# Second routing: gathered pairs 2 to 8 turned between expert 0's first chunks, and the first two indirect loads signalled one by one

**Profiler page.** The page is one execution under the profiler, slowest core; times in us unless marked ns, Lnnn a source line. Parts: engine busy times, 40 slices in busy tenths (PEclk is TensorE's granted clock), DMA queues, the critical chain, the costliest instruction groups (busy, mean ns, idle before and its releaser), DMA issues. The chain is left out here.

```text
span 2673.8 us, 39208 instructions
## 1 busy us (share of the span) xinstructions
PE 2481.8 (93%) x16700; PEld 1552.3 (58%) x16700; DVE 1122.2 (42%) x2162; ACT 752.6 (28%) x1546; POOL 50.6 (2%) x65
## 2 busy tenths in 40 slices
PE   8989999999899999978899999997999969988887
PEld 7856888888677778755433434344767743322223
DVE  5455633333787878786200000003466451111113
ACT  4345433333432222213111111112357531110002
POOL 0000000000000000000200000000000010000000
PEclk9989999999899999988899999998999979999999
DMA  5231322222210101025899999996240189999996
GB/s 203 107 141 77 117 92 98 95 104 97 77 50 32 50 32 50 32 111 231 309 384 401 382 392 382 397 378 253 95 158 2 64 320 423 428 428 428 427 427 261
DMA packets 57813, 570.47 MB, mean 213 GB/s; under 512 B 6783, under 2 KB 14983, under 8 KB 24744
## 3 DMA queue, kind: packets, MB, share of 16 engines
q1 hardware_dynamic: 50616, 544.37, 50.9%
q0 software_dynamic: 5584, 18.35, 2.3%
q10 hardware_dynamic: 1440, 5.24, 0.5%
HBM read 554.84 MB, written 13.11 MB: 212 GB/s over the span
## 5 line engine op out<-in xcount | busy, mean ns | idle before, releaser
L2921 PE MATMUL moe_gate<-ring,moe_xe_l 128*32 128x512 f32 (+1 forms) x1240 | 191.0, 597 | 14.1 <-DMA ring<-in_moe_gu 11.0
L3814 DVE SCALAR_TENSOR_TENSOR moe_hidden<-moe_hidden,moe_gate_rows,moe_up 128x512 f32<-128x512 f32 x31 | 23.2, 747 | 401.4 <-ACT moe_hidden L3743 401.4
L2921 PE MATMUL moe_up<-ring,moe_xe_l 128*32 128x512 f32 (+1 forms) x1240 | 189.0, 592 | 0.0
L3608 PE MATMUL experts_py_l<-ring,experts_turn_l 128*32 128x512 f32 (+1 forms) x1264 | 174.0, 606 | 12.9 <-DMA ring<-in_moe_down 10.3
L3840 DVE SCALAR_TENSOR_TENSOR residual<-experts_psc,mod,residual 128x512 f32<-128x512 f32 (+1 forms) x78 | 54.9, 708 | 306.8 <-PE experts_psc L3684 169.3
L1018 DVE TENSOR_TENSOR mlp_w_lo<-ring,mlp_w_hi 128x512 fp32r<-128x512 f32 x144 | 96.7, 688 | 97.2 <-ACT mlp_w_hi L963 97.0
L3743 ACT ACTIVATE moe_hidden<-moe_gate 128x512 f32<-128x512 f32 x31 | 18.5, 597 | 364.5 <-PE moe_up L2921 364.5
L963 ACT CAST mlp_w_hi<-ring 128x512 fp32r<-128x512 f32 x144 | 86.4, 618 | 122.2 <-PE mlp_acc L919 122.2
L3608 PEld LDWEIGHTS experts_py_l<-ring,experts_turn_l 128*32 128x32 f32 (+1 forms) x1264 | 50.4, 117 | 119.7 <-issue 94.5
L2921 PEld LDWEIGHTS moe_up<-ring,moe_xe_l 128*32 128x32 f32 (+1 forms) x1240 | 49.2, 115 | 107.2 <-issue 107.2
L2921 PEld LDWEIGHTS moe_gate<-ring,moe_xe_l 128*32 128x32 f32 (+1 forms) x1240 | 44.8, 115 | 96.8 <-issue 66.9
(11 more groups left out here) (614 smaller groups left out, 5079.9 us busy)
## 6 DMA issues: line engine op xcount, KB each, us to landing
ring<-in_moe_gu SPq DMA_DIRECT2D x91, 2048.0 KB, 11.1
ring<-in_moe_down SPq DMA_DIRECT2D x47, 2048.0 KB, 10.5
ring<-in_ada_w SPq DMA_DIRECT2D x24, 2048.0 KB, 7.7
moe_wide_early<-in_moe_gu SPq DMA_DIRECT2D x9, 2048.0 KB, 30.5
normed<-in_moe_gu SPq DMA_DIRECT2D x9, 2048.0 KB, 30.5
moe_wide_high<-in_moe_gu SPq DMA_DIRECT2D x9, 2048.0 KB, 30.5
moe_wide_low<-in_moe_gu SPq DMA_DIRECT2D x9, 2048.0 KB, 30.5
ring<-in_w_up SPq DMA_DIRECT2D x8, 2048.0 KB, 7.7
```

What stands on the lines that cost most here:

```text
L2921: last = core.nc.tensor.matmul(banks[m][at:at + n, :], xe_l[:, e, k, a:a + n], columns(2 * kk + m, FH * half, FH), start=(k == 0), stop=(k ...
L3608: last = nc.tensor.matmul(py_l[to:to + w, :], turn_l[:, c, i, a:a + w], columns(n, c, FH * half, FH), start=(f == 0), stop=(f == KD - 1), ...
```

**Timings so far.**

| what | us |
|---|---|
| median of 3 runs | 2670.44 (2670.24 to 2670.66) |
| the profiled execution, its own time | 2675.61 |
| its span in the trace | 2673.8 |

**Computes.**

```
aff = jax.nn.softmax((h @ router_w).astype(F32), axis=-1)
gate, idx = lax.top_k(jnp.swapaxes(aff, 1, 2), cap)      # cap = 64 tokens for each of 16 experts
xe = jax.vmap(lambda hb, ib: hb[ib])(h, idx)             # rows gathered for each expert
a = jnp.einsum('becd,edf->becf', xe, w_gate)
u = jnp.einsum('becd,edf->becf', xe, w_up)
ye = jnp.einsum('becf,efd->becd', jax.nn.silu(a) * u, w_down) * gate[..., None]
out = zeros(n, D).at[idx].add(ye)
```

**Modification.** Two edits in `route_stage`, both for `ctx=False` alone (with `ctx` the new expressions give what the old ones gave).

The semaphores of the indirect loads: pair 0 and pair 1 each get their own (16 each), pairs 2 and 3 share one, 4 and 5, and 6 and 7 (32 each). There are five in place of four.

TensorE's order: pair 0 is turned; then come chunk 0 of expert 0, pairs 1 and 2, chunk 1, pairs 3 and 4, chunk 2, pairs 5, 6 and 7, and chunk 3. The lists of the other engines are the same.

```diff
-        landed = [st.counter(f"route_landed{i}", 32) for i in range(len(groups) // 2)]
+        land = [j // 2 if ctx else min(j, 1 + j // 2) for j in range(len(groups))]
+        landed = [st.counter(f"route_landed{i}", 16 * land.count(i)) for i in range(land[-1] + 1)]
...
-                                                 bass.IndirectOffsetOnAxis(ap=index[:, j:j + 1], axis=0)).then_inc(landed[j // 2].handle, 16)
+                                                 bass.IndirectOffsetOnAxis(ap=index[:, j:j + 1], axis=0)).then_inc(landed[land[j]].handle, 16)
...
-                    pe.wait_ge(landed[j // 2].handle, landed[j // 2].at(32))
+                    pe.wait_ge(landed[land[j]].handle, landed[land[j]].at(16 * land.count(land[j])))
...
-                for j in range(len(groups)):
+                for j in range(len(groups) if ctx else 1):
                     gather(j)
...
                     for i in range(GU_CHUNKS):
                         first_expert(i)
+                        for j in ((1, 2), (3, 4), (5, 6, 7), ())[i]:
+                            gather(j)
```

**Effect.** About level: a run takes 0.26% more time than it did.

The changed kernel took 2677.69 us in the median of 7 runs (2674.26 to 2682.46). The kernel before took 2670.44 in 7 runs beside them (2668.26 to 2673.33). The ratio is 1.0026, with a 95% interval of 1.0015 to 1.0037: slower by 7.25 us in the medians.

What follows compares the result with a forecast made beforehand. The weight stream at 428 GB/s was taken to set the end, starting from chunk 7's landing: 2224.65 − 2217.5 = 7.15, taken as 7.2 us later, on the median 2670.44 gives 2677.6 us; range 2675.0 to 2680.6.

Steps and rivals of the forecast that it cites:

- the three signs of being wrong: Rate below 428 in the last 340 us before TensorE waits; chunk 7 out by 2213; no late TensorE waits for weights.
- Steps 1 and 2: Expert 0's start on TensorE: pair 0 alone gains 1.3 us; once it is turned and copied, chunk 0 starts 8.8 us earlier.
- Step 3: Chunk 0 on TensorE: 3.0 us pass at the low clock, the rest takes 1.95, so it ends at 2203.75.
- the two bounds of step 3: Chunk 0's clock: an earlier rise is 0.65 us better; no rise before the chunk's end is 1.95 us worse.
- Steps 4 to 6: TensorE's remaining turnings and chunks 1 to 3: chunk 6 issued 6.6 us later, chunk 7 9.3 us later, TensorE 1.0 us ahead.
- Step 7: Weight loads: chunk 6 lands 7.7 us after issue, chunk 7 at 2224.65 against 2217.5 before; the queue is full from there.
- The sum: Chunk 7's landing 7.15 us later, taken as 7.2, put on the median: 2677.6 us.
- Low clock through chunk 0: TensorE's clock stays low for all of chunk 0, chunk 7 goes 1.95 us later: + 9.1, 2679.6 us; chance 0.17.
- TensorE sets the end: TensorE's work, not the stream, bounds the stage: 2669.4 us, or 2661.6 with turnings hidden; chance 0.07.
- The small terms all fall well: Faster landing, early clock rise, quicker pairs, deeper queue around expert 0's start: 5.05 us later, 2675.5 us; chance 0.12.
- it doesn't do what it says: Chunk 0 still held until all pairs are there, so times stay those of before; chance 0.01.

Runs made afterwards that it cites:

- reordered loads: Against the changed kernel, SyncE issues chunks 9 and 10 ahead of chunk 6 and chunk 11 ahead of chunk 7; 2669.17 us, ratio 1.0003 to the kernel before.
- second trace of the change: The changed kernel profiled and timed once more, nothing altered; 2680.21 us against 2669.10 before, ratio 1.0039.
- the two versions with seven pairs in one run: Against the changed kernel, pairs 1 to 7 all turned behind chunk 0 (one run, untimed) or behind chunk 3 (2680.07 us, ratio 1.0049).
- the order alone: Against the changed kernel, TensorE's new order kept but pairs 0 and 1 share a semaphore as before; 2680.78 us, ratio 1.0050 to the kernel before.
- second trace of before: The kernel before profiled once more, nothing altered; one run, last loads at 415.04 us behind the stage's first indirect load.

**Why the prediction was right.**

**What bounds the kernel.** As predicted: 428 GB/s to the end, TensorE with time to spare and waiting for loads near the end. The reordered loads show that it is the cause. TensorE's waits for weights start sooner, as forecast, at mark 124.49 in place of 150.66, and none of the three signs of being wrong is there.

**Steps 1 and 2.** Pair 0 was said to be there 5.36 us behind its issue, with 6.0 as the other end. It was 4.76, outside both. The step failed in taking pair 1's delay, 5.32 us, for pair 0's. VectorE's copy ended 2.67 us after TensorE's start, as predicted:

```profile
2188.16 0.69 DVE L3312 COPY moe_xe_l<-route_bank 128x512 f32<-128x512 f32 x1 [6.44 <-PE route_bank L3069]
```

The sum left out the 0.26 us from the copy's end at 2188.85 to the start of chunk 0 at 2189.11, so that turning and copying took 2.93 us. Chunk 0 began at mark 7.69, and 8.06 was predicted.

**Step 3, the clock.** This is the term that was mis-sized. Chunk 0 took 2195.19 − 2189.11 = 6.08 us and not 4.95, since the clock rose later:

Windows, columns as in rows 1:

```profile
2193.00:2194.00 1.00, 1.00 (x4) 0.26 (x2) 0.00 (x0) 0.00 (x0) 0.00 (x0) 0.50 0.99 406
2194.00:2195.00 1.00, 1.00 (x6) 0.15 (x2) 0.00 (x0) 0.00 (x0) 0.00 (x0) 0.92 1.04 426
```

It was at the low level for 5 us of the chunk and at the high one from about 2194.2 on, mark 12.7; the prediction took mark 11.1 from the kernel before. In the second trace of the change the clock rose at mark 12.6, and chunk 0 took 6.00 us. Three more runs have the same list on TensorE up to the end of chunk 0 and began to turn at the same mark, 4.73 to 4.76: the reordered loads and the two versions with seven pairs in one run. There the clock rose at 11.0 to 11.1, as was predicted, and chunk 0 took 5.1 to 5.3 us. With the order alone the rise was at 12.5 and chunk 0 took 4.96, since TensorE had begun on pair 0 two us later:

TensorE with the order only:

```profile
2186.76 1.94 PE L3069 MATMUL route_bank<-ident,route_got 128*128 128x128 f32 x8 [7.74 <-DMA route_got<-token_rows,route_index]
2189.68 1.98 PE L2921 MATMUL moe_gate<-ring,moe_xe_l 128*64 128x512 f32 x4 [0.98 <-DVE moe_xe_l L3312]
...
2194.64 1.97 PE L3069 MATMUL route_bank<-ident,route_got 128*128 128x128 f32 x16
```

So the rise is fixed neither by TensorE's own start nor by the mark, and what sets it stays open here; all six values lie between the two bounds of step 3. Before the clock rose while TensorE did nothing but turn pairs. The Trainium skill ("TensorE: Matmul & The Clock Gate", "PE-mode transpose") says that transposes do not count as busy in the same way. By the trace of before that rule does not hold for these transposes of 32-bit floats.

**Steps 4 to 6.** Pairs took 0.92 to 0.95 us each in place of 0.9, and a chunk 3.59 with the switch behind it in place of 3.45. Together that is 0.6 us. With the 1.1 of the clock and less the 0.4 gained at the start, chunk 7 went at mark 27.60; 26.2 was predicted. By the same 1.4 us TensorE was 0.3 us behind at chunk 3 and not 1.0 ahead.

**Step 7, the stream.** A load with nothing or next to nothing ahead of it landed after 7.7 us, both for chunk 6 and for chunk 7, as priced. The fit that the Trainium skill ("DMA: Bandwidth & Descriptors", "Anatomy of one DMA") has for the path through GpSimd gives 6.8 us as an estimate. These loads by SyncE took 7.7, so the row decided rightly. The loss at chunk 7's landing was 8.6 us between the first two traces for a predicted 7.15, and 8.2 of it reached the last loads; in the second trace of before chunk 7 landed at 27.45, so that the loss there is 7.75. The step counts five gate and up chunks between chunk 3 and chunk 8, but there are four, chunks 4 to 7. Nothing hangs on it: chunk 9 landed at mark 40.2 and was first used at 52.8.

**The sum** was 7.2 us. The traces say 8.2, the runs 7.25 in the first set and 11.1 in the second. The mechanism was right, but that 2677.6 us met the median of 2677.69 so nearly is luck: in the traces the sum is 1.0 us short, for the clock's rise was priced too early by more than pair 0 was priced too late, and the medians move by more than that from one set of runs to the next, by up to 1.45 us for the kernel before and by 2.5 for the changed one.

**The rivals.** Low clock through chunk 0: in part, with 6.08 and 6.00 of 6.9 us in the two traces of the change. TensorE sets the end: excluded by the reordered loads. The small terms all fall well: they did not. That it doesn't do what it says: chunk 0 began 9.2 us earlier.

**What to carry to other kernels.**

Starting TensorE's work 9 us earlier was worth nothing here, since a stream of loads set the end. Before moving work, ask which loads wait for it, and what stands behind those loads in their queue: here 8.2 us hung on two waits in the middle of an in-order list, and three loads moved ahead in that list brought them back. Where the part ahead of the change varies by 13 us from one execution to the next, measure the stage from an event of its own: the last loads came again within 0.2 us, though marks near the clock's rise moved by half a microsecond and more.

**What I had not expected.**

The first of a row of indirect loads was usable 4.76 us after its issue, while the second, issued 1.35 us later, was used 6.67 us after the first one's issue in the kernel before. Chunk 0 behind pair 0 took between 4.96 and 6.08 us in six traces, by the moment of the clock's rise. Even with the same list on TensorE and the same start it was 5.1 to 5.3 us in three of them and 6.0 to 6.1 in two. And TensorE's clock fell once more in the changed kernel's first trace, behind the pause of 1.97 us ahead of expert 1: its first row there lasts 1.92 us, where the kernel before has 1.08. From that chunk to the next transpose it took 5.28 us (2214.54 to 2219.82), which is 1.7 more than in the second trace of the change; the last loads of the two traces are 0.04 us apart, so it cost nothing at the end.
